# Moving three conditioning steps of a two-block model from the second attention into the second gate stage

## The chip, the cores and the metric

The program runs on one NeuronCore of a Trainium2 chip. The metric is the device time of one execution in microseconds (us), the median over several runs. A change of under 0.2% (about 4.6 us here) is not told from none.

## The reference

Two blocks run one after the other on 256 tokens of width 1024, everything in float32. The first block has two layers, each with its own attention mixer and a mixture of 16 experts; the second block is a mixer of gated linear attention and a state-space part, with a gated feed-forward. Every layer is conditioned: a vector `c` goes through SiLU and one matrix, and the result is cut into six rows (shift, scale and gate, for the mixer and for the feed-forward).

```python
mod = silu_c @ w_ada[l] + b_ada[l]                                # block 1, layer l
sh1, sc1, g1, sh2, sc2, g2 = jnp.split(mod, 6, axis=-1)
h = modulate(rms_norm(x, norm1_g[l]), sh1, sc1)
y, yc = mixer_sublayer(h, hc, ...)                                # attention, then gated_merge
...
m_lat = jnp.split(jax.nn.silu(c) @ w_mod[layer] + b_mod[layer], 6, axis=-1)   # block 2

def gated_merge(gate_cols, f_mix, o_g, o_w, w_br_fourier, w_br_global, w_br_window, w_out):
    g = jax.nn.sigmoid(gate_cols).reshape(gate_cols.shape[:-1] + (N_BRANCH, D_MODEL))
    m = (g[..., 0, :] * (f_mix @ w_br_fourier) + g[..., 1, :] * (o_g @ w_br_global)
         + g[..., 2, :] * (o_w @ w_br_window))
    return m @ w_out
```

The conditioning does not depend on the tokens, so the six rows of block 2 can be computed at any time before block 2 needs them. Rows 3, 4 and 5 of block 2 (feed-forward shift, scale and gate) are needed late in block 2 and, row 5, during the second layer's experts.

## The kernel before, in words

**Engines and queues.** PE does the matmuls and the transposes, DVE and ACT take the results out of PSUM, SP issues the weight loads in one fixed order, POOL issues small DMAs that turn a conditioning row into columns. Each engine runs its own list in program order; semaphores tie them together.

**The weight ring.** All weights pass through a ring of four slots of 2 MB. `Slots.take` gives slots in turn, so the n-th load waits until the (n-4)-th user has released its slot; SP issues the loads in the order in which PE uses them.

**A conditioning step (M below).** `mod_step` (L1255 to L1290) takes one row of the table `mod_steps`: two slots (2 MB each) with a 1024x1024 piece of the matrix, 32 matmul instructions L1270 into one PSUM bank, then on DVE two operations (L2100 to L2108) that put the row into `gate_rows`, and for the row before it the columns that POOL's four DMAs (L2067) have turned meanwhile. `LATE_STEPS[l]` puts the steps into the attention of layer l, `GATE_STEPS[l]` behind periods of its gate stage.

**The second attention.** In layer 1 six steps k = 0 to 5 follow one another (two query tiles with three groups of four heads, 512 keys). In each step PE does, in this order: T(k), 16 transposes of the probabilities (L1247), four per head; S(k+2), the scores of the step after next (L1600); V(k), probabilities times values (L1643); and M(k) (L1646), if the table has one. DVE does N(k), the division by the row sum (L2244, four), what belongs to M(k-1), and R(k+2), scale, mask and row maximum of the scores (L2222, four). ACT does C(k), four copies of the transposed probabilities (L2833), E(k+2), four exponentials (L2816), and O(k), the copy of V(k)'s result (L2840).

PSUM has two pools of four banks. The banks that ACT empties are handed out in turn: T(k) takes four, one for each head, V(k) takes the fifth. So the fourth head of T(k+1) needs the bank of V(k), which O(k) frees, and on ACT O(k) stands behind E(k+2).

**The gate stage.** Six periods 3n + br follow (two halves n of 512 columns, three branches br). In each, PE multiplies both token tiles with a gate piece (slot load `rg`, 2 MB) and both with a branch piece (`rb`, 0.5 or 1 MB); ACT takes the sigmoid, DVE multiplies and adds. In period 0 a small product (L1513) stands between the two. If `GATE_STEPS[l]` names a period, M stands behind its branch product (L1440), and DVE's part of M behind the period's additions (L2348). After the six periods come `w_out` and the experts, whose loads go through the same ring.

In layer 0 the table already has steps in the attention (-1 to 5) and in the gate stage (0 to 2). In layer 1 it has six steps, -1 to 4, in the attention.

Of the kernel before, what the change touches and what calls it, by code (L numbers as in the profile page):

```python
# [97 lines left out]
def mod_steps():  # L98


    early = [((0, 0), None), (None, (0, 0)), ((0, 1), None), (None, (0, 1))]
    projected = {}
    first = {-1: ((0, 2), None), 0: ((0, 3), None), 1: ((0, 4), (0, 3)), 2: ((0, 5), (0, 4)), 3: ((1, 0), None),
             4: ((1, 1), (1, 0)), 5: ((1, 2), (1, 1))}
    gated = {0: ((1, 3), None), 1: ((1, 4), (1, 3)), 2: ((1, 5), (1, 4))}
    second = {-1: ((2, 0), None), 0: ((2, 1), (2, 0)), 1: ((2, 2), (2, 1)), 2: ((2, 3), None), 3: ((2, 4), (2, 3)), 4: ((2, 5), (2, 4))}
    return early, {0: first, 1: second}, {0: projected, 1: {}}, {0: gated, 1: {}}


def neighbours(l, seg):  # L110
# [53 lines left out]
def build(nc: bass.Bass, A, out):  # L164

    with ExitStack() as ctx:
# [169 lines left out]
        def slot_view(r, width=512):  # L336
            return slot(r).rearrange("p (k n) -> p k n", n=width)

        EARLY_STEPS, LATE_STEPS, PROJ_STEPS, GATE_STEPS = mod_steps()
        LAYERS = [  # L340
            dict(w_mod=A["w_ada"][0], b_mod=A["b_ada"], row=0),
# [2930 lines left out]
```

How the kernel before makes its waits and increments, by code:

```python
        def pe_block2(pe, T, next_slot, release, turn, turn_pair, bank, dense, broadcast_gate, fill):  # L432
# [3 lines left out]
            def rows_of(pool, r, c0, m, first=False):  # L436
                b = bank(pool)
                for k in range(KD):
                    if first and k % KH == 0:
                        pe.wait_ge(S("hT_ready_dve"), due("hT_ready_dve"))
                        pe.wait_ge(S("hT_ready_act"), due("hT_ready_act"))
                    mm = pe.matmul(b[0:m, 0:SEQ], slot_view(r)[:, k, c0:c0 + m], hT[:, k, 0:SEQ], start=(k == 0), stop=(k == KD - 1))
                mm.then_inc(S("full" + pool), 1)
# [1 line left out]
            def level(keys, queries, cross):  # L446
                for par in range(2):
                    rows_ = slice(64 * par, 64 * par + 64)
                    pe.wait_ge(S("freeD"), due("freeD"))
                    b = bank_of("D", T.n["freeD"])
                    for t in range(2):
                        for blk in range(2):
                            at = (2 * t + blk) * P
                            i = 1 - t if cross else t
                            mm = pe.matmul(b[:, at:at + P], keys[rows_, blk, t * P:t * P + P], queries[rows_, blk, i * P:i * P + P],
                                           start=True, stop=True)
                    mm.then_inc(S("fullD"), 1)
            r = next_slot()
            pe.wait_ge(S(f"slot_landed{r}"), due(f"slot_landed{r}", 2 * 16))
            rows_of("D", r, 256, 64, True)
            rows_of("D", r, 0, P)
```

## Time and profile before

| what | value |
|---|---|
| median of three runs | 2282.8 us (2281.15 to 2285.96) |
| the profiled execution's own time | 2283.96 us |
| its span, first to last instruction | 2282.1 us |
| PE busy | 2034.0 us, 89% of the span, 8620 matmuls |
| DVE, ACT busy | 675.7 us (30%), 430.7 us (19%) |
| data read and written by DMA | 598.24 MB, mean 262 GB/s |
| mean granted TensorE clock | 0.955 of full speed |
| chain that ended last | PE 69%, DMA 22%, DVE 4%, ACT 2%, issue 2% |

The first column of a timeline row is the start in us from the span's start, the second the duration, then engine, line and operation, `out<-in`, and in brackets the idle time of the engine before it with what ended it. L1270 is line 1270 of the kernel. A share of 1.00 for the clock is full speed (2.4 GHz), 0.50 is 1.2 GHz.

### The profile page before, as it was taken

The numbers are of one execution on the slowest core, as the hardware profiler recorded it, in microseconds if no ns is written. First come the engines' busy times: TensorE is split into PE (matmuls) and PEld (weight loads), VectorE is DVE, ScalarE is ACT, GpSimd is POOL, SyncE is SP. The second block draws the span as 40 slices with busy tenths as digits, with TensorE's granted clock in tenths as the row PEclk, the third lists the DMA queues.
The fourth block names the chain that finished last, engine by engine and source line by source line (L and its number), as shares of the span: only waits on it lengthen the run. The fifth ranks groups of instructions, "written<-read, shape, count | busy, mean of one in ns | idle before, by whom it ended". The sixth has DMA issues, their size and how long they took to land.

```text
span 2282.1 us, 21612 instructions
## 1 busy us (share of the span) xinstructions
PE 2034.0 (89%) x8620; PEld 1008.9 (44%) x8620; DVE 675.7 (30%) x1613; ACT 430.7 (19%) x884; POOL 21.5 (1%) x44
## 2 busy tenths in 40 slices
PE   6998999999988888899999997787767698999998
PEld 3444444445433333334544452342222265758863
DVE  2276111125112122124651131022211168730001
ACT  3045200014200000002250122113100042620000
POOL 0001000000000000000010000000000000000000
PEclk9999999999999999999999998999888898999999
DMA  9249153212699999996394549999999962123332
GB/s 372 77 161 365 51 199 123 99 74 111 278 428 431 428 428 428 428 428 257 136 354 147 193 166 416 423 421 425 429 429 428 430 220 76 48 100 122 137 138 83
DMA packets 112894, 598.24 MB, mean 262 GB/s; under 512 B 10535, under 2 KB 16503, under 8 KB 88091
## 3 DMA queue, kind: packets, MB, share of 16 engines
q1 hardware_dynamic: 107920, 591.82, 64.8%
q10 hardware_dynamic: 3595, 4.95, 0.6%
q8 instruction: 69, 1.13, 0.2%
q0 software_dynamic: 1280, 0.08, 0.0%
q14 instruction: 30, 0.25, 0.0%
HBM read 595.71 MB, written 1.05 MB: 261 GB/s over the span
## 4 chain that ended last, share of the span: by engine, by line
PE 69%; DMA 22%; DVE 4%; ACT 2%; issue 2%; SPq 0%; DVEq 0%; ACTq 0%
PE bank L1306 25%; DMA weight_ring<-in_w_up_e 14%; PE bank L1731 9%; PE bank L648 7%; PE bank L1760 4%; PE bank L669 3%; PE bank L1714 3%; DMA weight_ring<-in_w_down_e 3%; DMA weight_ring<-in_w_ada 2%; PE bank L1247 2%; PE bank L1270 2%; DMA arena<-in_w_up_e 2%; PE bank L443 2%; PE bank L1552 2%; PE bank L1482 1%
## 5 line engine op out<-in xcount | busy, mean ns | idle before, releaser
L1306 PE MATMUL bank<-weight_ring,arena 128*128 128x512 f32 (+1 forms) x1328 | 561.7, 584 | 4.4 <-ACT small L1174 2.1
L1306 PEld LDWEIGHTS bank<-weight_ring,arena 128*128 128x128 f32 x1328 | 252.1, 191 | 309.3 <-issue 299.4
L1731 PE MATMUL bank<-weight_ring,arena 128*64 128x512 f32 x832 | 247.0, 639 | 53.5 <-DMA weight_ring<-in_w_up_e 41.5
L1714 PE MATMUL bank<-weight_ring,arena 128*32 128x512 f32 x816 | 149.3, 759 | 69.7 <-DMA weight_ring<-in_w_up_e 55.1
L1760 PE MATMUL bank<-weight_ring,arena 128*64 128x512 f32 (+1 forms) x800 | 179.3, 593 | 16.1 <-DMA weight_ring<-in_w_down_e 14.9
L1731 PEld LDWEIGHTS bank<-weight_ring,arena 128*64 128x64 f32 x832 | 79.2, 148 | 178.9 <-issue 178.4
L3172 ACT ACTIVATE arena<-bank 64x512 f32<-64x512 f32 (+1 forms) x64 | 37.7, 590 | 623.1 <-PE bank L1731 396.9
L648 PE MATMUL bank<-arena,weight_ring 128*128 128x256 f32 x704 | 152.2, 379 | 1.2 <-DVE small L2411 1.2
L648 PEld LDWEIGHTS bank<-arena,weight_ring 128*128 128x128 f32 x704 | 133.7, 190 | 19.5 <-issue 1.4
L2712 DVE TENSOR_TENSOR arena<-bank,arena 32x512 f32<-32x512 f32 x96 | 65.9, 686 | 179.5 <-PE bank L1760 177.3
L1247 PEld LDWEIGHTS bank<-const,arena 128*128 128x128 f32 (+3 forms) x764 | 85.9, 160 | 71.9 <-issue 56.1
L1247 PE MATMUL bank<-const,arena 128*128 128x128 f32 (+3 forms) x764 | 102.5, 278 | 16.1 <-DVE arena L2244 4.3
L1760 PEld LDWEIGHTS bank<-weight_ring,arena 128*64 128x64 f32 (+1 forms) x800 | 53.6, 123 | 137.0 <-issue 112.1
L2697 DVE COPY arena<-bank 128x512 f32<-128x512 f32 (+1 forms) x32 | 17.8, 558 | 290.3 <-PE bank L1247 290.3
L1714 PEld LDWEIGHTS bank<-weight_ring,arena 128*32 128x32 f32 x816 | 38.2, 134 | 142.7 <-issue 139.2
L1731 PE MATMUL bank<-arena 128*64 128x512 f32 x192 | 91.7, 634 | 8.1 <-DMA weight_ring<-in_w_up_e 5.8
L1270 PE MATMUL bank<-weight_ring,silu_c 128*32 128x512 f32 x576 | 69.3, 624 | 15.5 <-DMA weight_ring<-in_w_ada 14.1
L669 PE MATMUL bank<-weight_ring,arena 128*128 128x512 f32 x176 | 75.8, 593 | 0.2 <-DVE arena L1024 0.2
L2920 ACT ACTIVATE arena<-bank 128x512 f32<-128x512 f32 x36 | 21.5, 597 | 287.6 <-PE bank L1306 287.5
L2342 DVE TENSOR_TENSOR arena<-bank,arena 128x512 f32<-128x512 f32 x24 | 16.6, 691 | 191.9 <-PE bank L1306 191.9
L1714 PE MATMUL bank<-arena 128*32 128x512 f32 x208 | 55.4, 719 | 19.1 <-DMA weight_ring<-in_w_up_e 19.1
L2585 DVE TENSOR_TENSOR arena<-bank,arena 32x512 f32<-32x512 f32 x32 | 22.0, 687 | 144.0 <-ACT arena L3172 143.4
(391 smaller groups left out, 1889.2 us busy)
## 6 DMA issues: line engine op xcount, KB each, us to landing
weight_ring<-in_w_up_e SPq DMA_DIRECT2D x52, 2048.0 KB, 14.2
weight_ring<-in_w_gate_e SPq DMA_DIRECT2D x51, 2048.0 KB, 16.7
weight_ring<-in_w_down_e SPq DMA_DIRECT2D x50, 2048.0 KB, 13.0
weight_ring<-in_w_in SPq DMA_DIRECT2D x25, 2048.0 KB, 12.3
weight_ring<-in_w_ada SPq DMA_DIRECT2D x24, 2048.0 KB, 12.3
arena<-in_w_down_e SPq DMA_DIRECT2D x14, 2048.0 KB, 15.4
arena<-in_w_gate_e SPq DMA_DIRECT2D x13, 2048.0 KB, 16.1
arena<-in_w_up_e SPq DMA_DIRECT2D x12, 2048.0 KB, 17.3
```

What stands on the lines that cost most here:

```text
L443: mm = pe.matmul(b[0:m, 0:SEQ], slot_view(r)[:, k, c0:c0 + m], hT[:, k, 0:SEQ], start=(k == 0), stop=(k == KD - 1))
L648: mm = pe.matmul(b[:, n * SEQ:n * SEQ + SEQ], slot_view(r)[:, k, blk * P:blk * P + P], h3T[:, k, :], start=(k == 0), stop=(k == KD - 1))
L669: mm = pe.matmul(bs[t][:, :], ffT[:, k, t * P:t * P + P], slot_view(r)[:, k - k0, :], start=(k == 0), stop=(k == FB - 1))
L1247: return pe.transpose(dst, src, ident[0:src.shape[0], 0:src.shape[0]])
L1270: mm = pe.matmul(b[at:at + 32, :], silu_pad[:, col:col + 32], wide(r)[:, k, n * 512:n * 512 + 512], start=(k == 0), stop=(k == KH - 1))
L1306: mm = pe.matmul(b[:, 0:c1 - c0], lhs[:, k, t * P:t * P + P], slot_view(r)[:, k, c0:c1], start=(k == 0), stop=(k == ks - 1))
L1552: mm = pe.matmul(b[:, :], xn2[:, t, every8(k)], pick[l][t], start=(t == 2 * s), stop=(t == 2 * s + 1))
L1714: mm = pe.matmul(b[c:c + R, :], xgT[1][:, KH * half + k, e, :], wide(r)[:, k, n * 512:n * 512 + 512], start=(half == 0 and k == 0), stop=( ...
L1731: mm = pe.matmul(banks_[n][c:c + R, :], xgT[l][:, KH * half + k, e, 0:R], wide(r)[:, k, n * 512:n * 512 + 512], start=(half == 0 and k == ...
L1760: mm = pe.matmul(b[64 * n:64 * n + R, :], hidT[:, KH * half + k, 0:R], wide(r)[:, k, n * 512:n * 512 + 512], start=(half == 0 and k == 0), ...
L2712: dve.tensor_tensor(out_g[rows_, s, n * 512:n * 512 + 512], b[64 * n + CAP * s:64 * n + CAP * s + CAP, :], gate2_b[l][rows_, s, n * 512:n ...
L3172: act.activation(silu_g[at:at + R, n, :], bank_of("D", job)[at:at + R, :], ACT.Silu).then_inc(S("silu_ready"), 1)
```

## The change

The table gives the second layer's attention three steps instead of six; the last three become the steps behind periods 0, 1 and 2 of the second layer's gate stage. PE, DVE, SP and POOL all read the same table, so their lists change together: SP's six loads for these steps now stand behind the loads of period 0, 1 and 2, POOL's turns of rows 3 and 4 follow the later steps.

```diff
@@ -103,8 +103,9 @@
     first = {-1: ((0, 2), None), 0: ((0, 3), None), 1: ((0, 4), (0, 3)), 2: ((0, 5), (0, 4)), 3: ((1, 0), None),
              4: ((1, 1), (1, 0)), 5: ((1, 2), (1, 1))}
     gated = {0: ((1, 3), None), 1: ((1, 4), (1, 3)), 2: ((1, 5), (1, 4))}
-    second = {-1: ((2, 0), None), 0: ((2, 1), (2, 0)), 1: ((2, 2), (2, 1)), 2: ((2, 3), None), 3: ((2, 4), (2, 3)), 4: ((2, 5), (2, 4))}
-    return early, {0: first, 1: second}, {0: projected, 1: {}}, {0: gated, 1: {}}
+    second = {-1: ((2, 0), None), 0: ((2, 1), (2, 0)), 1: ((2, 2), (2, 1))}
+    gated_1 = {0: ((2, 3), None), 1: ((2, 4), (2, 3)), 2: ((2, 5), (2, 4))}
+    return early, {0: first, 1: second}, {0: projected, 1: {}}, {0: gated, 1: gated_1}
```

## Rows read from the trace of the kernel before

**Rows 1.** Engines by stage: window, length, busy (instructions) of PE, PEld, DVE, ACT, POOL, clock, DMA share, GB/s
```profile
1160.00:1189.00 29.00, 24.72 (x206) 12.35 (x202) 17.35 (x42) 15.05 (x32) 4.30 (x8) 1.00 1.03 387
1189.60:1300.30 110.70, 110.70 (x264) 49.18 (x261) 13.43 (x31) 10.97 (x26) 0.00 (x0) 1.00 0.51 160
...
1400.00:1800.00 400.00, 301.14 (x1626) 116.68 (x1618) 75.66 (x169) 55.74 (x100) 0.00 (x0) 0.90 1.01 425
```

**Rows 2.** Timeline of PE in the second attention
```profile
1147.36 1.99 PE L1600 MATMUL bank<-arena 64*128 64x512 f32 x8
...
1160.44 3.64 PE L1270 MATMUL bank<-weight_ring,silu_c 128*32 128x512 f32 x32
1164.01 1.97 PE L1247 MATMUL bank<-const,arena 128*128 128x128 f32 x16
1165.90 1.99 PE L1600 MATMUL bank<-arena 64*128 64x512 f32 x8
1167.82 1.95 PE L1643 MATMUL bank<-arena 128*64 128x256 f32 x16
...
1177.42 1.95 PE L1643 MATMUL bank<-arena 128*64 128x256 f32 x16 [1.86 <-ACT arena L2833]
1180.39 3.64 PE L1270 MATMUL bank<-weight_ring,silu_c 128*32 128x512 f32 x32 [1.01 <-DMA weight_ring<-in_w_mod]
1183.96 1.97 PE L1247 MATMUL bank<-const,arena 128*128 128x128 f32 x16
1187.25 1.95 PE L1643 MATMUL bank<-arena 128*64 128x256 f32 x16 [1.33 <-ACT arena L2833]
```

**Rows 3.** Chain of waits in the second attention: start, us, what
```profile
1146.33 0.39 ACT arena L2840
...
1146.77 0.66 PE bank L1247 x4
```

**Rows 4.** Timeline of ACT in the second attention
```profile
1164.53 0.39 ACT L2840 ACTIVATE arena<-bank 128x256 f32<-128x256 f32 x1
...
1170.84 0.72 ACT L2816 ACTIVATE arena<-arena,small 128x512 f32<-128x512 f32 x1 [3.41 <-DVE small L2229]
...
1174.47 0.38 ACT L2840 ACTIVATE arena<-bank 128x256 f32<-128x256 f32 x1
1174.88 2.49 ACT L2833 ACTIVATE arena<-bank 128x512 f32<-128x512 f32 x4
```

**Rows 5.** Timeline of DVE in the second attention
```profile
1167.20 0.75 DVE L2222 CUSTOM_DVE_ANT_0 arena<-bank,const,sinks 128x512 f32<-128x512 f32 x1 [0.61 <-PE bank L1600]
...
1176.65 2.05 DVE L2244 TENSOR_SCALAR arena<-arena,small 128x512 f32<-128x512 f32 x4
```

**Rows 6.** Timeline of PE in the gate stages of the first and the second layer
```profile
280.21 3.64 PE L1270 MATMUL bank<-weight_ring,silu_c 128*32 128x512 f32 x32
283.78 41.47 PE L1306 MATMUL bank<-weight_ring,arena 128*128 128x512 f32 x96
...
1203.54 0.61 PE L1513 MATMUL bank<-small,const 2*128 2x16 f32 x4
```

**Rows 7.** Weight loads of the second gate stage: issue on SP, KB each, us from issue to landing
```profile
1203.64 0.37 SPq L1966 DMA_DIRECT2D weight_ring<-in_w_in  x1
...
weight_ring<-in_w_in SPq DMA_DIRECT2D x4, 2048.0 KB, 8.4
...
weight_ring<-in_w_in SPq DMA_DIRECT2D x1, 2048.0 KB, 7.8
...
weight_ring<-in_w_in SPq DMA_DIRECT2D x1, 2048.0 KB, 8.6
```

**Rows 8.** Engines by stage at the end of the first attention, columns as in rows 1
```profile
236.00:240.00 4.00, 2.00 (x12) 1.20 (x13) 1.75 (x6) 2.20 (x6) 0.00 (x0) 0.83 0.00 0
240.00:244.00 4.00, 3.25 (x18) 1.72 (x18) 0.00 (x0) 1.19 (x2) 0.00 (x0) 0.50 0.00 0
244.00:248.00 4.00, 4.00 (x23) 2.04 (x22) 0.22 (x2) 0.38 (x1) 0.00 (x0) 0.81 0.00 0
```

## The prediction

> **What bounds the kernel now.** First the engines by stage around the change. In the gate stage PE is busy all of 110.70 us, at the full clock, while the DMA engines are half used [rows 1]: whatever PE gets to do there lengthens the stage by its own duration. In the second half of the attention, 1160 to 1189, it is the other way round: PE is busy 24.72 of 29 us and the DMA is full, share 1.03 [rows 1]. So the question is whether the attention gives back as much as the gate stage takes. Third, the experts' stretch 1400 to 1800 runs at 425 GB/s with the DMA share at 1.01 [rows 1]; it starts when the last gate periods release their slots, so it is shifted as a whole and absorbs nothing.
>
> Then the timeline of PE in the attention, which shows M(2) at 1160.44, M(4) at 1180.39 and the steps between [rows 2]; and the chain of waits, which shows what else closes a step: ACT's copy O, then the last four transpose instructions (the fourth head of T), then the scores [rows 3]. That is the loop over the bank of V: without any M it still stands.
>
> **What the gate stage gains in length.** In the first layer's gate stage the same step stands between branch and gate products: M starts at 280.21, the next product at 283.78, 3.57 us later [rows 6]. Three of these: 10.7 us. Nothing hides them, since PE has no idle time there. DVE's part (about 2.3 us each: DVE is busy 13.43 of 110.70 us, rows 1) and POOL's turns are hidden: the columns are wanted one period later, DVE's next additions only after the next gate product. If that cover were gone, the next period's additions would be up to 2.3 us late, and nobody waits for them within a period. On POOL the eight small DMAs for rows 3 and 4 are the last of its list, so nothing is queued behind them.
>
> The loads cost more. Before, two slots go to each period, so SP has the next period's gate piece under way a whole period ahead. With M four slots go to periods 0, 1 and 2: a ring of four then holds just one period, and `rg` of period p+1 takes the very slot that `rg` of period p releases. SP can issue it only at the end of that gate product, and PE wants it after the branch product and M. One L1306 instruction is (110.70 - 0.54)/256 = 0.43 us [rows 1], so a branch product is 8 x 0.43 = 3.4 us in branches 0 and 2, and 6.9 us in branch 1. Cover of `rg` in period 1: L1513, which delays the next product by 0.54 us, 3.4 and 3.57, together 7.5 us; of `rg` in period 3: 3.4 + 3.57 = 7.0 us; of `rg` in period 2: 10.5 us. The issue follows the release by 0.1 us (1203.64 against 1203.54, rows 6 and 7). Four such loads in this stage land 8.4 us after issue in the median, between 7.8 and 8.6 [rows 7]. So with 8.5 us period 1 starts 1.0 us late and period 3 1.5 us late, period 2 not at all: 2.4 us (unrounded), with ends 1.2 us (7.8 each) and 2.8 us (8.6 each). M's own loads, 4 MB, are issued at the end of the M before and have the following gate and branch product, 17 us or more, to land: hidden. On SP the six loads now stand behind the pieces of period 0, which are thus issued two steps earlier; PE did not wait for those before (no idle time in rows 1), so that gains nothing.
>
> A rule of the Trainium skill weighs against this term: "DMA: Bandwidth & Descriptors", section "Anatomy of one DMA", puts a transfer at about 2 us fixed plus its bytes at 436 GB/s, an estimate of 6.8 us for 2.1 MB. By it both pieces would be there in time and the sum 2.4 us smaller. The rows say 7.8 to 8.6 us for the same transfer, and they decide.
>
> From period 3 on the order of slots is as before, so the loads of `w_out` and the experts meet the same releases, only later.
>
> **What the attention gives back.** Steps up to M(1) stay. I follow step 3 to the end without M(2) to M(4):
> - Step 3. T(3) no longer waits for M(2), but its fourth head needs O(2), which starts at 1164.53 [rows 4] behind E(4); E(4) is not changed, as its scores were taken before M(2). From the start of O to the start of the scores the chain takes 1146.33 to 1147.36 = 1.03 us [rows 2, 3]. So S(5) starts at 1165.56 instead of 1165.90 [rows 2]: 0.34 us gained of M(2)'s 3.57.
> - From S(5) to R(5) it is 1.30 us (1165.90 to 1167.20), from R(5) to E(5) 3.64 us (1167.20 to 1170.84) [rows 2, 4, 5]. Neither contains M. So E(5) starts 0.34 us earlier, and O(3), before at 1174.47, C(4), before at 1174.88, and V(4), before at 1177.42, which waits for C(4) [rows 2, 4], all start 0.34 us earlier: V(4) at 1177.08. M(3) stood in PE's idle time and gives nothing.
> - Behind V(4), which ends 1.95 us later, there was a wait of 1.01 us for the last weights, then M(4); T(5) started at 1183.96 [rows 2], 6.54 us after V(4)'s start. Now T(5) follows V(4) directly: 1.95 us. N(5) is not late: it took until 1178.70 [rows 5] behind DVE's part of M(3), and loses that.
> - From T(5) to the gate stage nothing changes: T(5) to V(5) is 3.29 us and V(5) 1.95 us [rows 2].
>
> Gain: 0.34 + (6.54 - 1.95) = 4.9 us. Ends: 4.6 us if S(5) gains nothing, and 14.7 us if no copy on ACT held PE up: 28.7 us from M(2) to the gate stage less the 14.0 us that PE works there beside the three M's (24.72 - 3 x 3.57). I take 4.9, since the chain shows the loop over O [rows 3].
>
> **What the clock does.** Without M PE is idle most of the time from 1169.5 to 1177 (only T(4) runs there). Before, the clock stays at 1.00 through 1160 to 1189 [rows 1]. The end of the first attention shows PE in short bursts, without M: the granted clock is 0.83, 0.50 and 0.81 in 236 to 248 [rows 8], 1.2 GHz for some 6.9 us of it, and back at full speed only inside the gate stage. PE was busy 3.25 us at the low level in 240 to 244 and at most 1.5 us (0.38 of 4) in 244 to 248; at the full clock this takes half as long, so 2.4 us were lost. I take these 2.4 us for the new end, where V(4), T(5), V(5) and the first gate products stand in a row on the path. Ends: 0 (the clock holds, as it did before) and 3.5 us (half of all 6.9 us).
>
> The page "TensorE: Matmul & The Clock Gate" of the Trainium skill, section "HAM oscillation — how this bites in real kernels", states the same against this change: a stage whose matmul bursts are parted by waits falls back to half the clock and starts each next burst there. By that, M was also what kept PE awake. Rows 8 agree in the first attention; that it happens here no row shows yet.
>
> **Sum.** 10.7 (M in the gate stage) + 2.4 (late gate pieces) - 4.9 (attention) + 2.4 (clock) = +10.6 us. The profiled execution took 2283.96 us, of which 2282.1 are the span; with the change 2294.6. It lies 1.2 us above the median of the three runs, 2282.8, so the predicted median is 2293.4 us, 0.46% slower.
>
> **The rivals.**
> - Only the matmuls count: the clock holds and the loads are in time. For it: the clock was 1.00 in this attention, and one load landed after 7.8 us; against it: T(4) alone in 7.5 us, and 7.8 is still over 7.0. Time: 10.7 - 4.9 = +5.8, 2288.6 us.
> - A wider fall of the clock: it begins in step 3, so that S(5) runs at half speed before R(5), and comes once more at the waits for the gate pieces. For it: gaps of over 1 us around T(3) as well; against it: the bursts of step 3 are closer. About 3.4 us more (one more stretch of 6.9 us at the half clock), loads at the slow end: +14.4, 2297.2 us.
> - On the other side: the attention shrinks to PE's own work. It would need the fourth head of T not to wait for O, or ACT and DVE to close the loop faster. For it: PE had under 5 us of idle time in 1160 to 1189; against it: the chain. Gain 14.7: 10.7 + 2.4 - 14.7 = -1.6, and -4.0 with the loads in time; 2281.2 or 2278.8 us. It decides from a gain of 13.1 us on.
> - Half of that: DVE and ACT, rid of M's share, gain some 3 us more than followed here, and the clock holds: +2 to +4, 2286 us, not told from no change.
>
> **How the numbers follow.** The forecast with its own range of 2290 to 2296 us gets 0.50, the matmuls alone 0.22, the wider fall of the clock 0.13, half of the gain 0.09, the attention at PE's own work 0.06. A change under 0.2% (4.6 us) cannot be told from none. Slower by more than that: the first three, less 0.02 for a lower end of the second, 0.83; within: 0.09 + 0.02 and half of the last case, 0.14; faster by more than it, with the other half, where the gain is beyond what I followed: 0.03. The range runs from 2286.5 to 2298.5 us: below it lie the other side and half of the fourth case, above it a part of the wider fall.
>
> **What would show it.** In the changed trace: M's in the gate stage 3.57 us apart from the next product; PE waiting for `in_w_in` ahead of periods 1 and 3 for 1 to 1.5 us and not ahead of period 2; S(5) some 0.3 us earlier, V(4) followed by T(5) without a gap, and V(5)'s end, now at 1189.2, at about 1184.3 with the full clock and up to 2.4 us later with the low one; a granted clock below 1.00 between 1172 and 1186; the experts' stretch the same length, only shifted. I am wrong if the attention ends before 1180, if the gate stage takes under 120 us, or if the experts' stretch changes its length by over 1 us.

## The result, and the profile after

The changed kernel takes 2293.72 us (median of 6 runs, 2291.22 to 2295.68), the kernel before 2283.91 us in the same comparison (6 runs, 2281.15 to 2287.44). The ratio is 1.0036, with a 95% interval of 1.0022 to 1.0051: slower by 5 to 12 us, in the medians by 9.8. Predicted were 2293.4 us and +10.6. The sum came out nearly right. Of its terms three were about right, and one, the clock, was not there in this execution.

The profiled execution took 2292.22 us, its span is 2290.4 us, 8.3 more than before. To place these 8.3 us I cut the trace at three instructions. **A** is the time from the start of M(1) to the router's small product that ends the attention (L1505 before, L1506 after; all lines are one higher now). **G** is the time from there to the first instruction behind the gate products (L1252, now L1253). The three instructions in PE's timeline of before, then the first and the last of them in that of after (its middle one, at 1185.78, stands in the timeline below):

```profile
1151.17 3.64 PE L1270 MATMUL bank<-weight_ring,silu_c 128*32 128x512 f32 x32
...
1189.13 0.55 PE L1505 MATMUL bank<-w_router,mod_cols 128*2 128x16 f32 x16
...
1300.32 1.46 PE L1252 MATMUL bank<-const 128*128 128x256 f32 x6
```

```profile
1152.84 3.64 PE L1271 MATMUL bank<-weight_ring,silu_c 128*32 128x512 f32 x32
...
1310.31 1.46 PE L1253 MATMUL bank<-const 128*128 128x256 f32 x6
```

| stretch | before | after | difference |
|---|---|---|---|
| start of the program to M(1) | 1151.17 | 1152.84 | +1.67 |
| A, second attention | 37.96 | 32.94 | -5.02 |
| G, second gate stage | 111.19 | 124.53 | +13.34 |
| behind it, to the end of the span | 981.78 | 980.09 | -1.69 |

The first and the last stretch run the same work in both kernels. In the twelve profiled executions of this study the work ahead of M(1) took 1151.2 to 1154.9 us and the work behind the gate stage 978.7 to 984.6 us (in three executions of the changed kernel alone 980.1, 984.6 and 982.2). That is scatter of one execution against another, not much smaller than the effect, and it is why the rest goes by A and G: +8.32 together.

First the same windows as in [rows 1], of the kernel after (columns as there):

```profile
1160.00:1189.00 29.00, 19.57 (x145) 11.75 (x144) 12.70 (x37) 15.43 (x33) 0.00 (x0) 1.00 0.30 122
1186.30:1310.30 124.00, 122.10 (x358) 51.70 (x357) 19.74 (x42) 10.92 (x26) 4.30 (x8) 1.00 0.67 223
```

In 1160 to 1189 PE went from 24.72 to 19.57 us of work, of which the last 2.7 us already belong to the gate stage (its first product starts at 1186.26), the DMA share from 1.03 to 0.30, and ACT stayed about where it was: the stretch is now run by ACT's and DVE's loop, and PE waits for it. In the gate stage PE is idle for the first time, 1.9 of 124 us. The experts' stretch, 1400 to 1800, is as full as before (DMA share 1.01, 425 GB/s).

PE's timeline of the second attention, to be held against [rows 2]:

```profile
1163.59 1.67 PE L1248 MATMUL bank<-const,arena 128*128 128x128 f32 x12 [1.42 <-DVE arena L2245]
1166.63 0.66 PE L1248 MATMUL bank<-const,arena 128*128 128x128 f32 x4 [1.36 <-ACT arena L2841]
1167.22 1.99 PE L1601 MATMUL bank<-arena 64*128 64x512 f32 x8
...
1172.94 1.67 PE L1248 MATMUL bank<-const,arena 128*128 128x128 f32 x12 [1.85 <-DVE arena L2245]
1176.22 0.66 PE L1248 MATMUL bank<-const,arena 128*128 128x128 f32 x4 [1.61 <-ACT arena L2841]
1178.73 1.95 PE L1644 MATMUL bank<-arena 128*64 128x256 f32 x16 [1.86 <-ACT arena L2834]
1180.61 1.97 PE L1248 MATMUL bank<-const,arena 128*128 128x128 f32 x16
...
1185.78 0.55 PE L1506 MATMUL bank<-w_router,mod_cols 128*2 128x16 f32 x16
```

T(3) and T(4) are now each cut in two: twelve transposes, then a wait of 1.36 and 1.61 us that ACT's copy O (L2841) ends, then the last four. That is the loop the prediction followed, and the chain of waits names it, as in [rows 3]:

```profile
1166.19 0.39 ACT arena L2841
1166.58 0.04 issue
1166.63 0.66 PE bank L1248 x4
...
1200.29 8.65 DMA weight_ring<-in_w_in
...
1247.39 7.84 DMA weight_ring<-in_w_in
```

The two DMA rows, 8.65 and 7.84 us long, are new: gate pieces that PE waits for. PE's timeline of the gate stage shows where, against [rows 6]:

```profile
1204.37 3.64 PE L1271 MATMUL bank<-weight_ring,silu_c 128*32 128x512 f32 x32
1208.99 20.87 PE L1307 MATMUL bank<-weight_ring,arena 128*128 128x512 f32 x48 [0.98 <-DMA weight_ring<-in_w_in]
1229.79 3.64 PE L1271 MATMUL bank<-weight_ring,silu_c 128*32 128x512 f32 x32
1233.36 17.43 PE L1307 MATMUL bank<-weight_ring,arena 128*128 128x512 f32 x40
1250.72 3.64 PE L1271 MATMUL bank<-weight_ring,silu_c 128*32 128x512 f32 x32
1255.28 7.13 PE L1307 MATMUL bank<-weight_ring,arena 128*128 128x512 f32 x16 [0.91 <-DMA weight_ring<-in_w_in]
```

Behind the second M the next product starts 3.57 us after M, behind the first and the third 4.62 and 4.56 us: pauses of 1.05 and 0.99 us, in the periods that the prediction named and not in the other.

Last the clock (the column before the last two), in the sparse end of the second attention and, of the same execution, at the end of the first, to compare with [rows 8]:

```profile
1172.00:1176.00 4.00, 1.67 (x12) 1.26 (x12) 2.33 (x7) 3.69 (x10) 0.00 (x0) 1.00 0.00 0
1176.00:1180.00 4.00, 1.92 (x16) 1.32 (x18) 2.14 (x6) 2.56 (x5) 0.00 (x0) 1.00 0.00 0
...
240.00:244.00 4.00, 3.25 (x27) 1.73 (x26) 0.22 (x2) 1.07 (x3) 0.00 (x0) 0.50 0.00 0
```

PE worked 1.67 and 1.92 of 4 us and the clock held at 2.4 GHz. At the end of the first attention it was at 1.2 GHz again.

### The profile page after: what moved, and what is told of

It reads as the page before. It is cut to its first block, busy times and chain, and to the rows that moved or that the text cites. A ratio compares the mean times of both kernels' runs of the same rounds, so it can differ in the third digit from the quotient of the medians.

```text
span 2290.4 us, 21612 instructions
## 1 busy us (share of the span) xinstructions
PE 2041.8 (89%) x8620; PEld 1009.0 (44%) x8620; DVE 675.8 (30%) x1613; ACT 430.4 (19%) x884; POOL 21.5 (1%) x44
## 3 DMA queue, kind: packets, MB, share of 16 engines
HBM read 595.71 MB, written 1.05 MB: 261 GB/s over the span
## 4 chain that ended last, share of the span: by engine, by line
PE 66%; DMA 23%; DVE 5%; ACT 3%; issue 2%; SPq 0%; DVEq 0%; ACTq 0%
PE bank L1307 24%; DMA weight_ring<-in_w_up_e 15%; PE bank L1732 9%; PE bank L649 7%; PE bank L1761 4%; PE bank L1715 4%; PE bank L670 3%; DMA arena<-in_w_up_e 3%; DMA weight_ring<-in_w_ada 3%; DMA weight_ring<-in_w_down_e 2%; PE bank L1248 2%; PE bank L444 2%; PE bank L1553 2%; PE bank L1271 1%; PE bank L1483 1%
## 5 line engine op out<-in xcount | busy, mean ns | idle before, releaser
L1732 PE MATMUL bank<-weight_ring,arena 128*64 128x512 f32 x832 | 251.6, 652 | 51.5 <-DMA weight_ring<-in_w_up_e 38.9
```

The lines of the kernel that those rows point to most:

```text
L1732: mm = pe.matmul(banks_[n][c:c + R, :], xgT[l][:, KH * half + k, e, 0:R], wide(r)[:, k, n * 512:n * 512 + 512], start=(half == 0 and k == ...
```

## The experiments

**What was open.** The theory after the first comparison: M in the gate stage costs its full length, the late pieces about 2 us, the attention gives back only what O's loop lets go, and the clock is not touched. Against it stood: that the attention gave back each M in proportion; that a late piece is only M's own time under another name; that the clock, not the loop, holds the attention's length; and for the clock itself, that one profiled execution need not stand for all.

All kernels in one table (A and G in us; the lowest clock is the lowest of a row of 4 us in the second attention):

| kernel | A | G | A + G | lowest clock | against before |
|---|---|---|---|---|---|
| before | 37.96 | 111.19 | 149.15 | 1.00 | |
| after | 32.94 | 124.53 | 157.47 | 1.00 | 1.0036 [1.0022, 1.0051] |
| e1_last_mid | 33.30 | 114.96 | 148.26 | 1.00 | 1.0007 [0.9994, 1.0020] |
| e2_no_loads | 32.94 | 122.49 | 155.43 | 1.00 | one run, 2291.35 us |
| e3_quarter | 32.94 | 124.59 | 157.53 | 1.00 | 1.0046 [1.0031, 1.0062] |
| e4_copy_first | 32.80 | 123.76 | 156.56 | 0.70 | one run, 2291.50 us |
| e5_copy_first_before | 38.15 | 111.19 | 149.34 | 1.00 | 1.0003 [0.9991, 1.0015] |
| e6_both | 33.11 | 114.96 | 148.07 | 1.00 | 0.9979 [0.9967, 0.9992] |
| e7_fill | 34.28 | 124.11 | 158.39 | 0.71 | one run, 2293.47 us |
| e8_again (after once more) | 34.51 | 124.13 | 158.64 | 0.77 | one run, 2297.79 us |
| e9_both_again (e6 once more) | 33.03 | 114.96 | 147.99 | 1.00 | 0.9998 [0.9990, 1.0007] |
| e10_look (after once more) | 34.28 | 123.91 | 158.19 | 0.57 | one run, 2297.04 us |

**e1_last_mid: two of the three steps go back.** Only the last step leaves the attention, and it stands behind period 1, where the next gate piece has 10.5 us of cover.

```diff
-    second = {-1: ((2, 0), None), 0: ((2, 1), (2, 0)), 1: ((2, 2), (2, 1))}
-    gated_1 = {0: ((2, 3), None), 1: ((2, 4), (2, 3)), 2: ((2, 5), (2, 4))}
+    second = {-1: ((2, 0), None), 0: ((2, 1), (2, 0)), 1: ((2, 2), (2, 1)), 2: ((2, 3), None), 3: ((2, 4), (2, 3))}
+    gated_1 = {1: ((2, 5), (2, 4))}
```

> Only the last conditioning step M(4) leaves the second attention, and it goes behind gate period 1 (the long branch) instead of period 2; M(2) and M(3) stay in the attention. Let A be the time from the start of M(1) to the router-shift product (37.96 us before, 32.94 us after the change) and G from there to the first instruction behind the gate products (111.19 and 124.53 us). Theory: M(2) and M(3) cost the attention next to nothing and M(4) with its wait costs 4.6 us, and behind the long branch no gate piece is late: A 33.4 us, G 114.8 us, A + G 148.2 us, about 1 us under before and 9 us under the change. Rival, each of the three steps costs the attention a third of 5 us: A 36.3 us, A + G 151 us. Second rival, a gate piece is late behind any step: G 115.8 us or more.

A is 33.30 us, only 0.36 longer than without any of the three. So of the 5.02 us that the change won in the attention 4.66 belong to M(4), and M(2) and M(3), 7.14 us of matmuls, won 0.36. The two rows of M in PE's timeline of e1:

```profile
1172.53 3.64 PE L1271 MATMUL bank<-weight_ring,silu_c 128*32 128x512 f32 x32
...
1180.15 1.95 PE L1644 MATMUL bank<-arena 128*64 128x256 f32 x16 [1.86 <-ACT arena L2834]
...
1226.38 3.64 PE L1271 MATMUL bank<-weight_ring,silu_c 128*32 128x512 f32 x32
1229.95 10.57 PE L1307 MATMUL bank<-weight_ring,arena 128*128 128x512 f32 x24
```

M(3) at 1172.53 sits ahead of a wait for ACT that it merely shortens. In the gate stage no piece is late, and yet G grew by 3.77 us and not by 3.57: a step behind a product costs 0.20 us more than the distance from its start to the next product's. Moving the one step that pays gives -4.66 + 3.77 = -0.9 us, not told from none.

**e2_no_loads: the steps without their weights.** The three steps in the gate stage multiply by a resident token tile and load nothing, so rows 3 to 5 of block 2 are not those of the model.

```diff
+                    resident = l == 2 and seg > 2
+                    if not resident:
+                        r0 = next_slot()
...
+                                if resident:
+                                    piece = X[:, k % 2, n * 512:n * 512 + 512]
...
-                if cur:
+                if cur and not (cur[0] == 2 and cur[1] > 2):
```

> The changed kernel, but the three steps in the second gate stage take no ring slots and load nothing: their matmuls read the token tile instead of the weights, so rows 3 to 5 of the second block's conditioning are not the reference's. Theory: the lengthening of the gate stage is 10.7 us of matmuls and 2 us of late gate pieces; without the loads the ring prefetches a period ahead again, so PE does not wait for in_w_in and G is 122.0 to 122.4 us (124.53 with the loads, 111.19 before); A stays 32.9 us. Rival, the pauses ahead of periods 1 and 3 come from the step itself (its bank or DVE's part): G stays 124.5 us. The clock in the second attention: theory 1.00 throughout; rival, it falls to 0.5 in some executions and costs up to 2.4 us.

PE's timeline where the pauses were has none:

```profile
1209.15 20.87 PE L1314 MATMUL bank<-weight_ring,arena 128*128 128x512 f32 x48
...
1254.46 7.99 PE L1314 MATMUL bank<-weight_ring,arena 128*128 128x512 f32 x18
```

G is 122.49 us, 0.1 over the theory's range and 2.04 under the kernel after, which is the sum of its two pauses. The rest over before, 11.30 us, is three times e1's 3.77. The rival with its 124.5 falls: the pauses are made by the loads and the slots that they take.

**e3_quarter: less matmul, the same loads.** Each of the three steps issues 8 of its 32 matmul instructions; rows 3 to 5 are then partial sums.

```diff
+                    ks = 1 if l == 2 and seg > 2 else KH
-                    for k in range(KH):
+                    for k in range(ks):
```

> The changed kernel with its loads as they are, but the three steps in the second gate stage do only a quarter of their matmuls (8 of 32 instructions; rows 3 to 5 of the second block's conditioning are incomplete). Theory: each step is also the cover of the next gate piece, so what PE saves (3 x 2.68 = 8.0 us) is mostly lost again to waits for in_w_in: 3.7 us ahead of period 1, 0.9 us ahead of period 2, 3.7 us ahead of period 3; G 122.8 us, 1.7 us under the changed kernel. Rival, PE's work alone sets the stage: G 116.5 us, 8.0 us under the changed kernel (0.35%).

72 of 96 instructions went, 8.0 us of matmuls, and G stayed at 124.59. Both numbers missed, the theory's by 1.8 us. PE's timeline, and the rows of the engines around the third wait:

```profile
1210.45 20.87 PE L1308 MATMUL bank<-weight_ring,arena 128*128 128x512 f32 x48 [3.01 <-DMA weight_ring<-in_w_in]
...
1233.94 17.43 PE L1308 MATMUL bank<-weight_ring,arena 128*128 128x512 f32 x40 [1.63 <-DMA weight_ring<-in_w_in]
...
1255.65 56.90 PE L1308 MATMUL bank<-weight_ring,arena 128*128 128x512 f32 x128 [3.28 <-DMA weight_ring<-in_w_in]
```

```profile
1255.60:1260.00 4.40, 4.35 (x7) 2.02 (x8) 0.00 (x0) 0.00 (x0) 0.00 (x0) 0.66 1.02 377
```

M had covered the loads: with M short, PE waits 7.92 us instead of 1.89. In sum the theory had these waits about right (8.3 us): ahead of periods 1 and 3 they were shorter than its 3.7, ahead of period 2 longer than its 0.9, since that piece landed 9.4 us after its issue (the others 8.1 and 7.6). What it lacked is the clock. Behind the wait of 3.28 us it was at 0.66 in the next 4.4 us, so the same 128 instructions took 56.90 us, against 55.20 in after, e8_again and e10_look: 1.7 of the 1.8 us. Behind the wait of 3.01 us it stayed at 1.00. In this stage, whose gate pieces arrive just in time, cutting PE's work alone won nothing.

**e4_copy_first: another order on ACT.** If O's place behind E holds the attention, O ahead of E shortens it.

```diff
                 for step, (s, t, grp) in enumerate(groups):
...
-                    if step + 2 < len(groups):
+                    if l == 0 and step + 2 < len(groups):
                         exponentiate(step + 2, *groups[step + 2])
                     act.wait_ge(S("fullA"), due("fullA"))
...
+                    if l and step + 2 < len(groups):
+                        exponentiate(step + 2, *groups[step + 2])
```

> The changed kernel, but in the second layer's attention ACT takes the copy O(k) of V(k)'s result before the exponentials E(k+2) instead of after them. Theory: the fourth head of T(k+1) waits only for the bank that O(k) frees; with O first T(3) and T(4) run without a gap before their last four instructions, S(5) starts about 1.5 us earlier and V(4) 1.4 us earlier (then held by E(5) and C(4) on ACT): A 31.5 us instead of 32.9 us, G as in the changed kernel. Rival, the scores and exponentials set the step and not the bank: A stays 32.9 us, and the last four instructions of T keep their wait of 1.4 to 1.6 us. The clock in the second attention: 1.00 by the theory.

The mechanism is as expected: T(3) and T(4) are no longer cut, S(5) starts 12.88 us after M(1) instead of 14.38, V(4) 24.52 instead of 25.89. But A is 32.80, not 31.5: V(4) took 2.40 us instead of 1.95, T(5) 3.13 instead of 1.97, at a clock of 0.87 and 0.70. PE's timeline of e4, then its clock:

```profile
1177.64 2.40 PE L1644 MATMUL bank<-arena 128*64 128x256 f32 x16 [3.72 <-ACT arena L2834]
1179.97 3.13 PE L1248 MATMUL bank<-const,arena 128*128 128x128 f32 x16
```

```profile
1176.00:1180.00 4.00, 2.36 (x17) 1.17 (x17) 1.53 (x4) 1.52 (x3) 0.00 (x0) 0.87 0.00 0
1180.00:1184.00 4.00, 3.11 (x18) 2.87 (x16) 0.00 (x0) 2.77 (x5) 0.00 (x0) 0.70 0.00 0
```

The obvious reading was the single wait of 3.72 us ahead of V(4), since no other kernel so far had such a wait in the second attention and none had lost the clock there.

**e7_fill: that reading tested.** This is e4's kernel, and in addition six idle matmuls (twelve instructions in the trace) fill the gap, in the bank that V(4) then overwrites; PE's wait for ACT's copies C(4) (the line with `turned`) now stands behind them.

```diff
-                    pe.wait_ge(S("freeA"), POOL + turned)
                     pe.wait_ge(S("freeA"), due("freeA"))
                     b = bank_of("A", T.n["freeA"])
+                    if l and step == 4:
+                        fill(b, 6)
+                    pe.wait_ge(S("freeA"), POOL + turned)
```

> The kernel of e4_copy_first (the changed kernel with O(k) ahead of E(k+2) on ACT in the second attention), and in addition six matmul instructions of 128x512 into the bank of V(4), in the gap ahead of V(4); V(4) overwrites them. They give no result and only keep PE busy for some 2.6 us of the 3.72 us gap. Theory (the fall of the clock to 0.87 and 0.70 in 1176 to 1184 of e4_copy_first was made by PE's long single wait): the granted clock is 1.00 in every stretch of the second attention, V(4) takes 1.95 us, V(4) to V(5) 5.2 us instead of 6.40, and from M(1) to the router's product it is 31.4 to 31.7 us, 1.2 less than the 32.80 of e4_copy_first. Rival (the fall has another cause, such as the sparse work of the whole stretch, or the time is set by ACT and DVE and not by the clock): the clock falls again or V(4) to V(5) stays near 6.4, and the stretch takes 32.5 us or more. The gate stage stays at 123.8 to 124.6 us.

The theory falls. The longest wait is now 1.92 us, and the clock fell all the same, in the middle of the filling, when PE had been busy for over a microsecond:

```profile
1176.25 4.15 PE L1253 MATMUL bank<-const 128*128 128x256 f32 x12 [1.92 <-ACT arena L2836]
1180.33 2.29 PE L1646 MATMUL bank<-arena 128*64 128x256 f32 x16
```

```profile
1177.00:1177.50 0.50, 0.50 (x4) 0.45 (x3) 0.46 (x2) 0.47 (x2) 0.00 (x0) 1.00 0.00 0
1177.50:1178.00 0.50, 0.50 (x3) 0.44 (x2) 0.46 (x2) 0.50 (x1) 0.00 (x0) 0.65 0.00 0
1178.00:1178.50 0.50, 0.50 (x3) 0.35 (x2) 0.13 (x1) 0.08 (x1) 0.00 (x0) 0.50 0.00 0
```

With most of it at the low level the fill takes 4.15 us (some 2.6 were expected), and A is the worse for it. So a wait as long as e4's is not needed.

**e8_again and e10_look: the changed kernel, unaltered, twice more.**

> The changed kernel once more, unaltered, for a second look at the clock in the second attention and at the late gate pieces. Theory (PE's longest wait there is 1.86 us, too short for the clock to fall, and this does not vary): granted clock 1.00 in every stretch between 1160 and 1190, 32.9 us from M(1) to the router's product, waits for in_w_in ahead of periods 1 and 3 of 0.9 to 1.6 us each and none ahead of period 2, gate stage 124.0 to 124.8 us, execution 2291 to 2295 us. Rival (the clock is at the edge, and falls in some executions): clock under 1.00 somewhere in 1172 to 1186 and 33.5 to 35.5 us instead of 32.9.

> The changed kernel once more, unaltered, as a third look at it, after 32.94 us and a clock of 1.00 in the first and 34.51 us with V(4) at 3.52 us and a clock down to 0.50 in the second. Theory (PE's instructions are the same to 0.01 us up to the fall, so what PE does does not settle it: the clock falls in some executions and in others not): either 32.9 us with the clock at 1.00, or 34.4 to 34.7 us with a fall of 3.4 to 3.6 us that begins 24 to 26 us behind M(1), and nothing between. Rival (the fall varies in size and place): a stretch between 33.2 and 34.2 us, or over 35. In both cases the late gate pieces are 0.5 to 1.2 us each ahead of periods 1 and 3.

In both the clock fell, so the theory of e8_again is wrong and its rival holds. First PE's timeline of e8_again, then its clock in windows of half a microsecond, then the step V(4) of e10_look:

```profile
1172.84 1.67 PE L1248 MATMUL bank<-const,arena 128*128 128x128 f32 x12 [1.85 <-DVE arena L2245]
1176.11 0.66 PE L1248 MATMUL bank<-const,arena 128*128 128x128 f32 x4 [1.60 <-ACT arena L2841]
1178.63 3.52 PE L1644 MATMUL bank<-arena 128*64 128x256 f32 x16 [1.86 <-ACT arena L2834]
```

```profile
1178.00:1178.50 0.50, 0.00 (x0) 0.00 (x0) 0.21 (x1) 0.50 (x1) 0.00 (x0) 0.95 0.00 0
1178.50:1179.00 0.50, 0.37 (x2) 0.30 (x4) 0.00 (x0) 0.08 (x1) 0.00 (x0) 0.50 0.00 0
...
1181.50:1182.00 0.50, 0.50 (x4) 0.00 (x0) 0.00 (x0) 0.00 (x0) 0.00 (x0) 0.64 0.00 0
```

```profile
1180.68 3.29 PE L1644 MATMUL bank<-arena 128*64 128x256 f32 x16 [1.86 <-ACT arena L2834]
```

Counted from M(1), every row of PE up to V(4) stands within 0.01 us of the first profiled execution: T(3) at 10.75, S(5) at 14.38, T(4) at 20.10, V(4) at 25.89. V(4) itself takes 3.52 and 3.29 us instead of 1.95, and that alone lengthens A by 1.57 and 1.34. The size follows from the rows: in e8_again the clock is low from about 1178.45 (0.95 in the window that begins at 1178.00) to 1181.86 (0.64 in the one at 1181.50), of which PE is busy from 1178.63 on, 3.23 us; half of that, 1.6, is lost. e10_look's A of 34.28 lies 0.1 under the range its theory gave, and between the two values there is nothing else: the fall is there or it isn't. The pauses for the late pieces were 0.62 + 1.02 and 0.42 + 0.98 us: where and about as expected, though PE's wait ahead of period 1, 0.55 and 0.36 us, is shorter than the lower ends that had been given (0.9 and 0.5). As a whole both executions, 2297.79 and 2297.04 us, lie above the 2291 to 2295 us of e8's theory and above all six runs of the first comparison. The clock is the smaller part of that: of the 5.6 us by which e8's span exceeds the first one, 1.57 lie in A and 4.53 behind the gate stage, in work that no edit touches.

The end of the first attention, from which the prediction had taken the clock's price [rows 8], varies too. All twelve profiled executions do the same work there, and the clock fell in each of them, but it stayed low for 3.4 us in five, 6.8 in four (before is one) and 10.2 in three (after is one). In e8_again the window that stands at 0.50 in rows 8 is at full speed:

```profile
240.00:244.00 4.00, 3.90 (x30) 2.14 (x31) 0.22 (x2) 0.43 (x2) 0.00 (x0) 1.00 0.00 0
```

**e6_both, e9_both_again, e5_copy_first_before: is there a version that beats both?** e6 is e1 with e4's order on ACT; here M(3) stands in the gap ahead of V(4). e9 is e6 unaltered. e5 is the kernel before with e4's order.

> The kernel of e1_last_mid (only the last step leaves the attention and stands behind period 1 of the gate stage) with O(k) ahead of E(k+2) on ACT in the second attention. Theory (the fourth head of T waits for the bank that O frees, and M(3) fills PE's gap ahead of V(4), so the clock holds): T(3) and T(4) are not split, the clock stays at 1.00, and from M(1) to the router's product it is 32.2 to 33.0 us instead of 33.30; the gate stage stays at 115.0 us. Both together 147.2 to 148.0 us against 149.15 of the kernel before, so 1 to 2 us faster than it: 2282.5 to 2284 us where the kernel before takes 2284, a ratio of 0.9992 to 0.9996, hardly told from none. Rival (the copy's order gives nothing as long as M(2) stands behind step 2, since PE is then late and not O): 33.3 us, 148.3 together, ratio 1.000. Rival on the other side (E(k+2), now later by O, delays N and C): over 33.8 us.

> The kernel of e6_both once more, unaltered (the last step behind period 1 of the gate stage, O(k) ahead of E(k+2) in the second attention), since its median lay 4.6 us under the kernel before while its profiled attention and gate stage were only 1.1 us shorter (148.07 against 149.15). Theory (the trace's 1.1 us is all, and the rest was scatter): 147.6 to 148.4 us for the two stages, ratio 0.9985 to 1.0005. Rival (there is a gain outside these two stages, or one that a profiled execution does not show): ratio 0.9975 to 0.9985 once more, under 0.999 with its whole interval.

> The kernel before with only one thing changed: O(k) ahead of E(k+2) on ACT in the second attention; all six steps stay there. Theory (beside M the loop over O hardly decides: M(2) covers it behind step 2, M(3) fills the gap ahead of V(4), and M(4) waits for its load): from M(1) to the router's product 37.4 to 38.0 us (37.96 before), gate stage 111.2, together 148.6 to 149.2, ratio 0.9990 to 1.0005. Rival (the order of O and E is worth several us in itself, which would explain the 4.6 us of e6_both): ratio 0.997 to 0.9985.

e6's trace has T(3) and T(4) whole, the clock at 1.00 and A at 33.11, 0.2 under e1 and 0.1 above what the theory gave. Its median lay 4.6 us under the kernel before, more than its A + G of -1.08 can explain. The same kernel once more, on another chip, gave 0.9998 with A + G at 147.99: e9's theory holds, and the 4.6 us did not come back; only the 1.1 us of the trace did. In e5 V(4) comes 0.42 us earlier, but M(4) then waits 1.63 us for its weights instead of 1.01 [rows 2]:

```profile
1182.02 3.64 PE L1270 MATMUL bank<-weight_ring,silu_c 128*32 128x512 f32 x32 [1.63 <-DMA weight_ring<-in_w_mod]
```

so A is 38.15, 0.15 over the expected range, and nothing is won. By the trace e9 is the best at 1.2 us under before; by its runs it is not told from it.

## Why the prediction was right, and which step failed

| step | predicted | measured |
|---|---|---|
| three M in the gate stage | +10.7 | +11.3 (e2 less before) |
| late gate pieces | +2.4 | +2.0 (after less e2); 1.6 and 1.4 in e8, e10 |
| what the attention gives back | -4.9 | -5.0 (A, at the full clock) |
| clock at the end of the attention | +2.4 | 0 (after), 1.6 (e8), 1.3 (e10) |
| sum | +10.6 | +8.3, +9.5 and +9.0 (A + G); +9.8 in the medians |

- **M in the gate stage: right, 0.6 too small.** The price was read from M's start to the next product in the first layer [rows 6]. e1 and e2 show 3.77 us a step: the change from the product to M costs another 0.20, which lies ahead of M's start and so outside the two rows I had subtracted (in after it is 3.64 us from the branch product's start at 1200.73 to the first M at 1204.37, where 8 x 0.43 = 3.44 would do). What makes it was not tried.
- **Late gate pieces: right in place and nearly in size.** Pauses ahead of periods 1 and 3, none ahead of period 2, because of the four slots. Landing took 8.7, 7.7 and 7.8 us, where 8.4 had been taken for each, and 0.1 from release to issue [rows 7]. The estimate of 6.8 us, by the Trainium skill's page "DMA: Bandwidth & Descriptors", section "Anatomy of one DMA — SWDGE (gpsimd) path", would have had no pause at all; but the page gives its figures for loads that GpSimd issues, and these are issued by SyncE. The trace disagrees with 6.8 us here: the six such loads followed in after and e3 took 7.6 to 9.4 us.
- **The attention: right by its parts.** S(5) won 0.36 (predicted 0.34), M(3) nothing, M(4) with its wait 4.66 (predicted 4.6); e1 separates them. The rival that the attention shrinks to PE's own work is excluded by the cut T(3) and T(4), and "half of the gain" by A.
- **The clock: the step that failed.** I wrote "I take these 2.4 us for the new end", from the end of the first attention [rows 8]. In the first profiled execution nothing of it was there, in two more 1.57 and 1.34 us. The place was right (1178 to 1183), the size was not: in rows 8 the low level lasts 6.9 us with three steps under it, here 3.4 us with V(4) alone, partly while PE was idle. And I had given one value for something that differs from execution to execution. At its very source, the end of the first attention, one execution shows 6.9 us at the low level and others 3.4 or 10.2 (and the 2.4 had left out the low part of 236 to 240). The attention of the changed kernel ran in five profiled executions (after, e2, e3, e8, e10): the fall is in two. With e4 and e7, which have no M there either, it is in four of seven; in the five with M(3) still in that gap (before, e1, e5, e6, e9) in none. So that M kept PE awake, as the prediction had it, fits all twelve, but twelve are few, and what decides in a given execution stays open: PE's rows are alike to 0.01 us in those that fell and those that did not. One rival is untested: e2 and e3, which held, ran on one chip, e8 and e10, which fell, on two others, so the chip or the session may have a part in it; e4, on the chip of e2 and e3, fell, but with another order on ACT.
- **Sum.** The rival with +5.8 would have needed the loads in time, and the one with +14.4 falls at both waits for the gate pieces: behind these, 1 us each, the clock stayed at 1.00. The forecast lies 1.1 to 2.3 us above the three profiled executions and 0.8 above the difference of the medians: the clock's term was 0.8 to 2.4 us too large and the late pieces 0.4 to 1.0, and the 0.6 us by which M was too cheap made part of it good. That the median came within 0.4 us of the forecast is luck: besides these errors of opposite sign, the kernel before took 1.1 us more in this comparison (2283.91) than the 2282.8 to which the sum was added. One rival's figure does not follow from its own terms: with 3 us more gained and the clock holding, 10.7 + 2.4 - 4.9 - 3 is +5.2, not +2 to +4; A excludes that gain all the same. One sign was badly chosen: that a change of over 1 us behind the gate stage would prove me wrong. It changed by 1.7 us, and does so by up to 6 from execution to execution of the same work.

## What to carry to other kernels

What a stage gives back when work is taken out is not that work's length: follow the loop that remains (here bank, copy, transpose, scores), step by step, and price each removed piece on its own; of 10.7 us of matmuls taken out 5.0 came back, 4.7 of them from one step. Where work goes into a stage that is full, count its loads as well as its instructions: taking slots of a ring makes the next load be issued later, even when the bandwidth is half free. Judge a change of a few us by the stretches it touches, and a term that rests on the clock by several profiled executions.

## What the runs showed of the hardware that was not expected

- The same instructions at the same times after M(1), to 0.01 us, met a granted clock of 1.00 in one execution and of 0.50 in another (after and e8_again, up to V(4)). At the end of the first attention the same work met a low clock for 3.4, 6.8 or 10.2 us, in different executions.
- A fall needs no long wait: in e8_again the longest one in that stretch was 1.86 us, in e7 1.92 us, and there the clock fell while PE was busy. The page "TensorE: Matmul & The Clock Gate" of the Trainium skill, section "A second HAM failure mode: psum-queue depth-cycling", says of a kernel in bf16 that many short pauses of PE between its groups of matmuls made the clock come and go. These rows agree with it better than with the single long wait that I had first taken for the cause.
- Loads of the same 2 MB, from the same queue, landed between 7.6 and 9.4 us after their issue (after and e3). Each of the six had other loads issued before it landed, so what made one of them take 9.4 us stays open.
- The runs of one kernel (e6, e9) gave 0.9979 [0.9967, 0.9992] and 0.9998 [0.9990, 1.0007] in two sessions on two chips, on a program that did not differ: an interval of this width did not cover what a change of session and chip can do.
